# Sample attention: the products of probabilities with values alternate between the two requests of a pair, in five slots

### What does this kernel compute?

```python
# sample group: 8 requests x 8 new tokens, 2048 cached keys in 16 pages of 128 rows of 160 values each
s = (einsum('bqhr,bkr->bhqk', ql, c_kv) + einsum('bqhd,bkd->bhqk', qp, k_pe)) * scale   # latent (M)
p = softmax(where(key_pos <= pb, s, -inf))
o_lat = einsum('bhqk,bkr->bqhr', p, c_kv)                                               # values: the latents
...
s = einsum('bqhd,bqkd->bqhk', qa, k) * (A_HEAD_DIM ** -0.5)                             # sparse (D), top-k keys
p = softmax(where(valid, s, -inf))
o = einsum('bqhk,bqkd->bqhd', p, v)
```

### What was edited?

`values(p, g)` now does group g of both requests of the pair, the two alternating product by product, and `VALUES` puts one group in each of the slots 1 to 5. `v_done` counts 5 a pair where it counted 10, and every wait for it is renumbered: a pair's two requests now are done at the same count, at the end of slot 5.

```diff
--- before.py
+++ after.py
@@ -2636,7 +2636,7 @@
 
 
     TURN = [(0, 1), (2,), (3, 4), (), (), (), (), ()]
-    VALUES = [(), ((0, 0), (0, 1)), ((0, 2), (0, 3), (0, 4)), ((1, 0),), ((1, 1),), ((1, 2),), ((1, 3), (1, 4)), ()]
+    VALUES = [(), (0,), (1,), (2,), (3,), (4,), (), ()]
     O_SLOT = 3
 
     def turned_in(p, j):
@@ -2719,8 +2719,8 @@
                 e.wait_ge(S.kl_done, 1)
             keys_low(e, r)
 
-        def values_done(p, b):
-            e.wait_ge(S.v_done, 10 * p + 5 * b + 5)
+        def values_done(p):
+            e.wait_ge(S.v_done, 5 * p + 5)
 
         def pages(r):
             page_load(e, T, r, pg[r], cache, SLOTS[1 if M else 2][r])
@@ -2742,18 +2742,18 @@
         low(3)
         if M:
             for r in range(4, DEC_B):
-                values_done(r // 2 - 2, r % 2)
+                values_done(r // 2 - 2)
                 pages(r)
                 low(r)
         else:
             for r in range(5, DEC_B):
-                values_done((r - 5) // 2, (r - 5) % 2)
+                values_done((r - 5) // 2)
                 pages(r)
                 low(r - 1)
             low(DEC_B - 1)
         if M:
             for r in (0, 1):
-                values_done(2, r)
+                values_done(2)
                 page_load(e, T, r, T.pg[:, r, :, :], next_cache, r)
             for r in (0, 1):
                 e.wait_ge(S.next_kh, r + 1)
@@ -2826,19 +2826,20 @@
                 mm = e.transpose(bank(j)[0:DEC_T, 0:P], Pb[:, PAST:SKEYS], T.ident[:, :])
             mm.then_inc(S.bank_ps, 1)
 
-        def values(p, b, g):
+        def values(p, g):
             gone(e, ("p", p, g))
-            if b == 0 and g == 0 and p > 0:
+            if g == 0 and p > 0:
                 e.wait_ge(S.o_done, p)
             if p == 0 and g == 4:
                 e.wait_ge(S.newv_in, 16)
-            r = 2 * p + b
-            out = T.ps[64 * b:64 * b + 64, 5, 0:VW]
             for k in range(4 if g < 4 else 1):
                 kr = P if g < 4 else DEC_T
-                c = k * P + 64 * b
-                rhs = pg[r][:, 4 * g + k, VAT:VAT + VW] if g < 4 else newv[:, r, :]
-                mm = e.matmul(out, pt(g)[0:kr, c:c + 64], rhs, start=g == 0 and k == 0, stop=g == 4)
+                for b in range(2):
+                    r = 2 * p + b
+                    c = k * P + 64 * b
+                    rhs = pg[r][:, 4 * g + k, VAT:VAT + VW] if g < 4 else newv[:, r, :]
+                    mm = e.matmul(T.ps[64 * b:64 * b + 64, 5, 0:VW], pt(g)[0:kr, c:c + 64], rhs,
+                                  start=g == 0 and k == 0, stop=g == 4)
             mm.then_inc(S.v_done, 1)
 
         def turn_o(p):
@@ -2883,8 +2884,8 @@
                 if p > 0:
                     for g in TURN[j]:
                         turn_p(p - 1, g)
-                    for b, g in VALUES[j]:
-                        values(p - 1, b, g)
+                    for g in VALUES[j]:
+                        values(p - 1, g)
                 if p > 1 and j == O_SLOT:
                     turn_o(p - 2)
                 if M and p == PAIRS and j == 2:
@@ -2916,7 +2917,7 @@
             return
         e.wait_ge(S.bank_ps, q + 1)
         if p > 0:
-            e.wait_ge(S.v_done, 10 * p - 5 + g + 1)
+            e.wait_ge(S.v_done, 5 * p - 5 + g + 1)
         rows, w = (P, 512) if g < 4 else (DEC_T, P)
         if me == "A":
             e.activation(pt(g)[0:rows, :], bank(("p", p, g))[0:rows, 0:w], ACT.Copy).then_inc(S.out_act, 1)
@@ -2984,7 +2985,7 @@
                     high(e, 2 * p + 1)
                 if not M and p == PAIRS and j == 5:
 
-                    e.wait_ge(S.v_done, 20)
+                    e.wait_ge(S.v_done, 10)
                     split_ahead[0](e)
                 if M and p == PAIRS and j == 5:
                     for r in (0, 1):
@@ -3099,7 +3100,7 @@
             e.wait_ge(S.rinv_done, 2 * p + 2)
 
         def output(p):
-            e.wait_ge(S.v_done, 10 * p + 10)
+            e.wait_ge(S.v_done, 5 * p + 5)
             if p > 0:
                 e.wait_ge(S.bank_ps, jobs[("o", p - 1)][0] + 1)
             if M:
@@ -3157,7 +3158,7 @@
         e.wait_ge(S.next_kl, 2)
 
     def values_over(e):
-        e.wait_ge(S.v_done, 10 * PAIRS)
+        e.wait_ge(S.v_done, 5 * PAIRS)
 
     return (sync, scalar, vector, gpsimd, tensor), left, values_over, (first_high, first_low)
```

### What did one profiled run look like?

How to read it: one execution, slowest core, us unless ns; L and a number is a source line. 1 busy time by engine, 2 the same in 40 slices (tenths; PEclk the granted TensorE clock), 3 DMA queues, 4 the chain that set the end, 5 groups by cost and what they waited for, 6 DMA issues and landing times. The chain is left out here.

```text
span 2974.5 us, 47671 instructions
## 1 busy us (share of the span) xinstructions
PE 2800.4 (94%) x17282; PEld 2384.9 (80%) x17298; DVE 1877.7 (63%) x2776; ACT 1284.7 (43%) x2369; POOL 1123.8 (38%) x846
## 2 busy tenths in 40 slices
PE   8999999888898899999999999998889999999997
PEld 8999879655566789998699997785656677999975
DVE  6766374579773377663696753735897644877536
ACT  5554243454443345542455532335544432555423
POOL 3555531240122045556355563312401130555643
PEclk9999999999999999999999999999998999999999
DMA  4333442300123313333423334413001233133344
GB/s 126 99 85 107 142 158 68 142 1 1 72 75 139 115 29 99 85 100 141 163 82 95 90 123 141 156 35 142 1 19 64 97 123 99 49 94 95 103 142 145
DMA packets 239771, 285.62 MB, mean 96 GB/s; under 512 B 12481, under 2 KB 205553, under 8 KB 233473
## 3 DMA queue, kind: packets, MB, share of 16 engines
q1 hardware_dynamic: 232704, 220.61, 24.0%
q0 software_dynamic: 6912, 62.92, 5.8%
HBM read 279.33 MB, written 3.88 MB: 95 GB/s over the span
## 5 line engine op out<-in xcount | busy, mean ns | idle before, releaser
L165 DVE TENSOR_TENSOR wlo<-raw,whi 128x1024 fp32r<-128x1024 f32 (+2 forms) x206 | 295.7, 1436 | 357.8 <-ACT whi L157 357.1
L157 ACT ACTIVATE whi<-raw 128x1024 fp32r<-128x1024 f32 (+2 forms) x206 | 215.2, 1047 | 465.2 <-PE ps L174 455.2
L936 PE MATMUL ps<-xth,pwh 128*128 128x296 f32 x1280 | 382.5, 299 | 4.4 <-ACT up L744 2.4
L938 PE MATMUL ps<-xth,pwl 128*128 128x296 f32 x1280 | 382.1, 299 | 0.0
L937 PE MATMUL ps<-xtl,pwh 128*128 128x296 f32 x1280 | 380.9, 298 | 0.0
L172 PE MATMUL ps<-whi,hth 128*128 128x512 f32 (+1 forms) x880 | 350.1, 398 | 9.4 <-DVE wlo L165 9.3
L174 PE MATMUL ps<-whi,htl 128*128 128x512 f32 (+1 forms) x880 | 346.9, 394 | 0.0
L173 PE MATMUL ps<-wlo,hth 128*128 128x512 f32 (+1 forms) x880 | 346.9, 394 | 0.0
L628 DVE TENSOR_TENSOR pwl<-wsum,pwh 128x512 fp32r<-128x512 f32 x240 | 182.4, 760 | 186.6 <-ACT pwh L624 183.2
L628 DVE TENSOR_TENSOR pwl<-raw,pwh 128x512 fp32r<-128x512 f32 x320 | 269.6, 844 | 11.6 <-ACT pwh L624 11.6
L878 POOL TENSOR_TENSOR wsum<-raw 128x512 f32<-128x512 f32 x80 | 103.8, 1298 | 442.0 <-DVE pwl L628 381.3
(11 more groups left out here) (462 smaller groups left out, 7169.2 us busy)
## 6 DMA issues: line engine op xcount, KB each, us to landing
raw<-in_ffn_w_in SPq DMA_DIRECT2D x176, 512.0 KB, 4.3
raw<-in_ffn_w_out SPq DMA_DIRECT2D x176, 512.0 KB, 3.4
raw<-in_w_o SPq DMA_DIRECT2D x16, 512.0 KB, 6.4
raw<-in_w_in SPq DMA_DIRECT2D x16, 507.0 KB, 3.9
gb<-in_ln_g SPq DMA_DIRECT2D x6, 512.0 KB, 5.5
gb<-in_ln_b SPq DMA_DIRECT2D x6, 512.0 KB, 6.7
raw<-in_w_in SPq DMA_DIRECT2D x8, 338.0 KB, 3.7
x<-in_x_prompt SPq DMA_DIRECT2D x3, 512.0 KB, 7.1
```

What stands on the lines that cost most here:

```text
L157: e.activation(dst, T.raw[:, s, 0:width], ACT.Copy).then_inc(S.hi_done, 1)
L165: e.tensor_tensor(w_lo, T.raw[:, s, 0:width], w_hi.bitcast(F32), ALU.subtract).then_inc(S.split_done, 1)
L936: e.matmul(out, w_hi, block_b(0, q, k), start=k == 0 and opens, stop=False, skip_group_check=not opens)
L938: mm = e.matmul(out, w_lo, block_b(0, q, k), start=False, stop=k == K2 - 1, skip_group_check=not opens)
```

### What were the times without the change?

| what | value |
|---|---|
| time, median of 3 runs | 2973.58 us (2970.53 to 2978.18) |
| span of the profiled execution | 2974.5 us |
| TensorE matmul busy | 2800.4 us, 94% |
| TensorE weight load busy | 2384.9 us, 80% |
| VectorE busy | 1877.7 us, 63% |
| ScalarE busy | 1284.7 us, 43% |
| GpSimd busy | 1123.8 us, 38% |
| products with values, M, 128x64 by 128x128 | 512 instructions, 67.2 us busy, 282 ns mean |
| products with values, D, 128x64 by 128x64 | 512 instructions, 42.2 us busy, 233 ns mean |

### What was predicted before the run?

The prediction took TensorE to bound both sample stages. Per layer, +4 us (latent pairs 1 and 2), -6.6 (pair 3 and drain) and -4.5 (sparse) made -7; twice, -14 us, giving 2960 us, range 2946 to 2973.

### Did it help?

Faster: a run takes 0.75% less time than it did.

The median fell from 2974.86 us (4 runs, 2970.53 to 2978.18) to 2950.76 us (4 runs, 2947.18 to 2956.04). The estimated ratio is 0.9925, with a 95% interval of 0.9908 to 0.9942. The profiled execution has a span of 2948.4 us, where the one before had 2974.5 us.

A forecast was written before the change was run, and what follows sets the result against it.

The forecast's parts named there:

- Products on different halves overlap, read from the one place that already alternated (0.69 us for 16): Value products, both sample stages: alternating column halves overlaps them; 16 took 1.96 us (latent), 1.15 us (sparse), 0.69 us where alternated.
- That is 44 us of TensorE, 3.6 us a pair in the latent stage and 1.9 in the sparse one: Value products: a pair's 64 instructions fall from 7.5 to 3.9 us (latent), 4.4 to 2.5 us (sparse); about 44 us altogether.
- TensorE sets the pace in both stages: Latent and sparse attention: TensorE issues nearly back to back and the other engines wait for it.
- The later gather adds 2 us to each of these pairs: Latent pairs 1 and 2: gather moves from 829.9 to about 836.4, exponential from 845.82 to 847.8; each gets 2 us longer.
- the sum's terms in pair 1: Latent chain from gather to exponential: 836.4 + 6.6 (landing) + 1.1 (key copy) + 2.4 (subtract) + 1.3 (transpose, copy-out) = 847.8.
- The latent stage's pair 3 gains 3.6 us and its drain 3: End of latent attention: pair 3 gains 3.6 us, the drain about 3 us, where the next block's keys limit it.
- The sparse stage gains 4.5 us a layer, after 1 to 2 us lost to the later subtract: Sparse attention, with a fifth page slot: 1.5 us in each of four pairs, less 1 to 2 us, gives about 4.5.
- the sum for the two stages: Latent and sparse attention: +4 - 6.6 - 4.5 = -7 us a layer, twice -14 us.

### Why was the prediction right in direction and low in size?

The prediction was 2960 us in a range of 2946 to 2973; measured were 2950.8 and, once more, 2953.5 us.

The main cause of the gain is that products on the two halves of the array's columns overlap when they follow each other. A run of 16 product instructions fell from 1.96 to 1.10 us in the latent stage and from 1.15 to 0.69 us in the sparse one, with the duration of each unchanged, and TensorE's time for them fell from 109.4 to 57.9 us. With the same order and slots but both requests on one half of the columns (nothing accumulated, request 1's output left out), the runs were back at 1.96 and 1.15 us, TensorE spent 99.1 us on the products and the kernel took 2991.0 us. So the halves give 41.2 of the 51.5 us, and 40 us of the whole time. With the slots of the change and, within each group, all products of request 0 ahead of those of request 1 the kernel took 2976.1 us, no faster than before.

What works against it is the gather of the next pages, which now leaves later, and VectorE's top-k selection. They keep two of the latent stage's pairs from getting shorter.

Step by step (a pair runs from its exponential to the next; the drain is the work behind the last pair's exponential):

- *Products on different halves overlap, read from the one place that already alternated (0.69 us for 16).* Right; the sparse stage came to the very same 0.69 us. The Trainium skill, TensorE: Matmul & The Clock Gate, Part 3 on packing small matmuls, says that small matmuls on different tiles of the array run concurrently, and has 2.38 times for three tiles of 32 columns. The trace agrees in kind: here two halves of 64 give 1.96 / 1.10 = 1.8 times in the latent stage and 1.7 times in the sparse one.
- *That is 44 us of TensorE, 3.6 us a pair in the latent stage and 1.9 in the sparse one.* The overlap was nearly that: 41.2 us against the run with both requests on one half. The whole drop was 51.5 us, 4.0 and 2.4 us a pair, because a term was missing. The sum took all old products as runs of 16 (7.5 and 4.4 us a pair), but half of them stood in runs of 8, and the groups of instructions say 67.2 / 8 = 8.4 and 42.2 / 8 = 5.3 us a pair. The 10.3 us on top of the overlap went with one half only, too, most likely through the new grouping.
- *TensorE sets the pace in both stages.* This step failed for the latent stage's pairs 1 and 2. VectorE, busy with the top-k selection, ends together with TensorE there: before the change its last maximum ended at 845.78 us and the exponential began at 845.82. When all groups were alternated in slots 1 and 2 (of 8 slots in a pair), so that the gather left as early as before the change, these pairs still took 29.5 to 30.6 us, as before, and ScalarE waited 3.45 us for VectorE's maxima in pair 1. So an early gather alone does not bring in the 4 us of TensorE that each of these pairs lost; what moving the top-k steps would bring was not tried.
- *The later gather adds 2 us to each of these pairs.* Right in mechanism and low in size. They took 2.5 to 3.6 us longer (29.9 to 32.4, 30.15 to 32.8 in the first layer). The gather left 20.9 us after the exponential instead of 14.0, and the pages, the copy of the keys, the subtract and the transpose came one after the other, with 11.5 us from the gather to the next exponential. Of the sum's terms in pair 1, the pages landed in 6.3 us (6.6 taken), and the transpose with its copy took 1.8 us (1.3 taken): TensorE had waited 3.22 and 2.71 us, its granted clock had fallen from 1.00 to 0.50, and four transposes took 1.09 us for 0.60. The prediction had no term for the clock. The longest of these pairs, 33.74 us in the second layer, has about 1.1 us more of it; in a second profile of the same kernel that pair took 32.6 us.
- *The latent stage's pair 3 gains 3.6 us and its drain 3.* Right: 3.75 and 4.30 us in the two layers, and 4.1 and 5.2 us in the drain, of which the stretch behind it, with a wait of 0.97 us for the next block's keys, gave back 1.4 and 1.5.
- *The sparse stage gains 4.5 us a layer, after 1 to 2 us lost to the later subtract.* This term was mis-sized; it was 6.8 and 9.1 us. The sum took 1.5 us a pair where its own working gave 1.9, and 2.4 were saved. The loss was smaller, too: TensorE now waits 1.36 us for the keys, but the wait of 1.48 us for the exponential that stood just behind is down to one of 0.44 us for a copy. The first layer gained less than the second partly by the clock: there one pair, with a granted clock of 0.50 near its start, took 18.1 us, and the same pair of the second layer 16.95.

So the sum for the two stages was -14 us and it came to -18.8 us: pairs 1 and 2 got longer than forecast, and the sparse stage gained more, which partly cancel. The rest of the gap to the measured 24.1 us lies in prompt attention and the dense layers, which the change doesn't touch: 7.3 us in one profile of the change and 3.4 us in the other. The prediction had nothing there, and its cause is open. The granted clock of TensorE in one stretch there was 0.60 in the profile before and 0.86 and 1.00 in those of the change, but the profile with 1.00 gained less than the one with 0.86.

Of 51.5 us taken from TensorE, 18.8 us arrived. The largest part of the rest is in the latent stage's pairs 1 and 2: they lost 4.0 us of work each (32.0 us over 8 pairs) and got 2.9 us longer on average, which is 4 x 6.9 = 27.6 us.

### What carries over to other kernels?

When products use at most half of the array's columns, put products of the two halves next to each other, one by one; a place in the same kernel that already does it gives the price per instruction. Before counting a saving on one engine, look at which other engine ends within a microsecond of it at the same point: here VectorE did, and two latent pairs in each layer gained nothing. Merging two units of work also merges the moment at which their inputs are released, so work out where a transfer that starts on that release now lands. And where the engine then waits, look at the granted clock behind the wait as well as at the wait.

### What did the runs show of the hardware that was not expected?

One change of halves in a run of 16 product instructions (8 on one half of the columns, then 8 on the other) is enough to save 0.38 us of 1.96 in the latent stage (128 values wide) or 0.18 us of 1.15 in the sparse one (64 wide); full alternation saves 0.86 and 0.46 us. So "not alternated" is not "not overlapped". Separate targets and no accumulation alone save nothing: 1.96 and 1.15 us stayed as they were.

Behind a wait of 3.22 us for the pages, which ended at 840.96 us, and through the next of 2.71 us for the keys, TensorE's granted clock was 0.50, from 842 to 848 us, where it had been 1.00 before the change, and over the two sample stages its mean fell from 0.97 to 0.92 in the first layer and 0.94 in the second. The waits that a later transfer adds are not the whole of its price.
